# Expert weights in units of 2 MB with 16 KB pieces, a ring of 11 places, and the gather in four column groups folded by a stacked identity

## The diff under test

A unit of expert weights becomes 2 MB: four neighbouring rows of the matrix a partition, which are 16 KB in a row in memory, against two rows and 8 KB. The ring has 11 places of 2 MB, as many bytes as before; its last place is made of the residual stream's tile and of the first quarter of w_out. The order of units is gate, up, gate, up, down, down. The gather puts each half row of each of the two token chunks into a column group of its own, and a matmul with a stacked identity (`fold`) adds the two chunks as it turns the rows, where two transposes stood. The first loads take other waits, since a place is now twice as large.

```diff
@@ -47,10 +47,11 @@
 
 MAX_PASSES = E + SEQ * TOP_K // SLOTS - 1
 TABLE = MAX_PASSES + 1
-UNITS = 12
-RING = 20
-PLACES = RING + 2
-UNIT = 2 * F
+UNITS = 6
+PLACES = 11
+HALF = 2 * F
+UNIT = 4 * F
+ROWS = 4
 MOST = SEQ // SLOTS
 NOT_ROUTED = -16384.0
 
...
@@ -114,6 +116,7 @@
     c[:, C_NUM:C_NUM + TABLE] = np.arange(TABLE)
     c[:, C_FULL:C_FULL + MOST] = np.arange(MOST) * SLOTS
     c[:, C_FULL] = -1.0
+    c[:, C_FOLD:C_FOLD + 2 * SLOTS] = np.tile(np.eye(2 * SLOTS), (TC, 1))
     pos = np.arange(SEQ)
 
     def angles(at, dim):
...
@@ -148,15 +151,17 @@
             return ctx.enter_context(nc.semaphore(name))
 
 
-        ring = sb("ring", [P, RING * UNIT])
-        wout_a = sb("wout_a", [P, KC - 2, D])
-        acc = sb("acc", [P, TC, D])
+        ring = sb("ring", [P, (PLACES - 1) * UNIT])
+        late = sb("late", [P, UNIT])
+        acc = late[:, 0:HALF].rearrange("p (c d) -> p c d", c=TC)
+        wout_first = late[:, HALF:2 * HALF].rearrange("p (k n) -> p k n", n=D)
+        wout_a = sb("wout_a", [P, KC - 4, D])
         xs = sb("xs", [P, TC, D])
 
         def in_place(u, at, *dims):
 
             n = int(np.prod(dims))
-            v = ring[:, u * UNIT + at:u * UNIT + at + n]
+            v = ring[:, u * HALF + at:u * HALF + at + n]
             if len(dims) == 1:
                 return v
             if len(dims) == 2:
...
@@ -275,19 +281,15 @@
 
         def place(n):
 
-            if n < 15:
+            if n < PLACES - 1:
                 return ring[:, n * UNIT:(n + 1) * UNIT]
-            if n == 15:
-                return wo_flat[:, 0:UNIT]
-            if n < PLACES - 1:
-                return ring[:, (n - 1) * UNIT:n * UNIT]
-            return acc[:, :, :].rearrange("p c d -> p (c d)")
+            return late[:, :]
 
         def unit(e, u):
             return place((e * UNITS + u) % PLACES)
 
         def w_in_unit(u):
-            return place(4 + u)
+            return ring[:, (4 + u) * HALF:(5 + u) * HALF]
 
 
         x_in = [sem(f"x_in{c}") for c in range(TC)]
...
@@ -360,26 +362,27 @@
 
         block = ctx.enter_context(nc.Block())
 
-        def in_twos_out(t):
-
-            return t.rearrange("r (j k p) -> r j k p", k=2, p=P)
-
-        def in_twos(t):
-
-            return t.rearrange("r (j p k) -> r j k p", k=2, p=P)
+        def by_row_out(t):
+
+            return t.rearrange("r (k p) -> r k p", k=ROWS)
+
+        def by_row(t):
+
+            return t.rearrange("r (p k) -> r k p", k=ROWS)
 
         def rows_of(b, m):
 
-            return b[:, m // 2 * 2 * P:(m // 2 + 1) * 2 * P].rearrange("e (p k) -> e k p", k=2)[:, m % 2, :]
-
-        w_by_unit = [(w, 2 * j) for j in range(4) for w in (w_gate, w_up)] + [(w_down, 2 * j) for j in range(4)]
+            return b[:, m // ROWS * ROWS * P:(m // ROWS + 1) * ROWS * P]\
+                .rearrange("e (p k) -> e k p", k=ROWS)[:, m % ROWS, :]
+
+        w_by_unit = [(w_gate, 0), (w_up, 0), (w_gate, ROWS), (w_up, ROWS), (w_down, 0), (w_down, ROWS)]
 
         def load_unit(sp, e, u):
 
 
             w, k = w_by_unit[u]
-            sp.dma_start(unit(e, u).rearrange("p (k n) -> p k n", k=2),
-                         w[0, e, k * P:(k + 2) * P, :].rearrange("(p k) n -> p k n", p=P)).then_inc(unit_in[u], 16)
+            sp.dma_start(unit(e, u).rearrange("p (k n) -> p k n", k=ROWS),
+                         w[0, e, k * P:(k + ROWS) * P, :].rearrange("(p k) n -> p k n", p=P)).then_inc(unit_in[u], 16)
 
 
         @block.sync
...
@@ -397,28 +400,28 @@
                 if u0 == 0:
                     sp.dma_start(cst[:, P:], consts[:, P:]).then_inc(cst_in, 16)
             for i in range(4):
-                sp.dma_start(wout_a[:, 2 * i:2 * i + 2, :] if i < 3 else wout_b,
+                sp.dma_start((wout_first, wout_a[:, 0:2, :], wout_a[:, 2:4, :], wout_b)[i],
                              w_out[0, 2 * i * P:2 * (i + 1) * P, :]
                              .rearrange("(k p) n -> p k n", p=P)).then_inc(wout_in[i], 16)
-            for u in range(4):
-                load_unit(sp, 0, u)
-            for g, (_, _, width, u0) in enumerate(PROJ):
-                sp.wait_ge(proj_done, 2 * g + 2)
-                for j in range(KC * width // UNIT):
-                    e, u = divmod(4 + u0 + j, UNITS)
-                    if e:
-                        sp.wait_ge(unit_in[u], 16 * e)
-                    load_unit(sp, e, u)
-
-            for n, (done, value) in enumerate(((qk_turned, 7), (qk_turned, 7), (oproj_done, 4), (pv_done, len(PAIRS)),
-                                               (oproj_done, 8), (logits_done, 1), (logits_done, 1), (r_step, R_PSUM),
-                                               (residual_done, 1))):
-                e, u = divmod(13 + n, UNITS)
-                sp.wait_ge(done, value)
-                if done is residual_done:
-                    sp.wait_ge(xs_done, TC)
-                sp.wait_ge(unit_in[u], 16 * e)
+            def load_early(n, *waits):
+                e, u = divmod(n, UNITS)
+                for done, value in waits:
+                    sp.wait_ge(done, value)
+                if e:
+                    sp.wait_ge(unit_in[u], 16 * e)
                 load_unit(sp, e, u)
+
+            load_early(0)
+            load_early(1)
+            load_early(2, (proj_done, 2))
+            load_early(3, (proj_done, 6))
+            load_early(4, (proj_done, 8))
+            load_early(5, (proj_done, 10))
+            load_early(6, (qk_turned, 7))
+            load_early(7, (pv_done, len(PAIRS)))
+            load_early(8, (oproj_done, 8), (logits_done, 1))
+            load_early(9, (r_step, R_PSUM))
+            load_early(10, (residual_done, 1), (xs_done, TC))
             sp.wait_ge(tab_ready, 1)
 
             freed, upto = -1, None
...
@@ -593,13 +596,13 @@
 
             def rows_out(n):
                 act.wait_ge(gathered, n)
-                act.activation(in_twos_out(xrow), in_twos(banks[X_BANK][:, 0:256]), ACT.Copy).then_inc(xrow_ready, 1)
+                act.activation(by_row_out(xrow), by_row(banks[X_BANK][:, :]), ACT.Copy).then_inc(xrow_ready, 1)
 
             def one_pass(p, first):
-                act.wait_ge(unit_used[7], p + 1)
+                act.wait_ge(unit_used[3], p + 1)
                 if not first:
                     act.wait_ge(gu_turned, p)
-                act.activation(in_twos_out(gurow), in_twos(banks[ROWS_BANK][:, :]), ACT.Copy).then_inc(gurow_ready, 1)
+                act.activation(by_row_out(gurow), by_row(banks[ROWS_BANK][:, :]), ACT.Copy).then_inc(gurow_ready, 1)
                 if first:
                     act.wait_ge(biases_done, 1)
                     act.dma_start(bd, b_down[0].rearrange("e (j n) -> e j n", j=2)).then_inc(bd_in, 16)
...
@@ -829,54 +833,53 @@
 
                 pe.wait_ge(S_ready, n)
                 for c in range(TC):
-                    for q in range(4):
-                        last = pe.matmul(banks[X_BANK][q * SLOTS:(q + 1) * SLOTS, 0:256], S[:, c, :],
-                                         xs[:, c, q * 256:(q + 1) * 256], start=(c == 0), stop=(c == TC - 1))
+                    for j in range(2):
+                        q = 2 * c + j
+                        last = pe.matmul(banks[X_BANK][q * SLOTS:(q + 1) * SLOTS, :], S[:, c, :],
+                                         xs[:, c, j * 512:(j + 1) * 512], start=True, stop=True)
                 last.then_inc(gathered, 1)
 
             def turn_x(n):
 
                 pe.wait_ge(xrow_ready, n)
-                for m in range(2):
-                    last = pe.transpose(banks[X_BANK][:, 256 + m * P:256 + (m + 1) * P], xrow[:, m * P:(m + 1) * P], ident)
+                for kk in range(ROWS):
+                    last = pe.matmul(banks[X_BANK][:, kk * 2 * SLOTS:(kk + 1) * 2 * SLOTS], xrow[:, kk * P:(kk + 1) * P],
+                                     fold, start=True, stop=True)
                 last.then_inc(xrow_turned, 1)
 
             def gates_and_ups(e):
 
-                for j in range(4):
+                for j in range(2):
                     for u in (2 * j, 2 * j + 1):
                         pe.wait_ge(unit_in[u], 16 * e + 16)
-                    for kk in range(2):
-                        k = 2 * j + kk
-                        x_k = xT[:, kk * P + j * SLOTS:kk * P + (j + 1) * SLOTS]
+                    for kk in range(ROWS):
+                        x_k = xT[:, (2 * kk + j) * SLOTS:(2 * kk + j + 1) * SLOTS]
                         for side in range(2):
                             for half in range(2):
                                 at = kk * F + half * 512
                                 q = 2 * side + half
                                 last = pe.matmul(banks[ROWS_BANK][q * SLOTS:(q + 1) * SLOTS, :], x_k,
                                                  unit(e, 2 * j + side)[:, at:at + 512],
-                                                 start=(k == 0), stop=(k == KC - 1))
-                            if kk == 1:
```

(72 more changed lines are left out.)

## The program it belongs to

```python
for l in range(DEPTH):
    hn = rms_norm(x, attn_norm[l])
    proj = hn @ w_in[l]
    ...   # grid attention and dilated window attention, 8 heads each
    mix = jnp.concatenate([rms_norm(oa, out_norm_a[l]), rms_norm(ob, out_norm_b[l])], axis=-1)
    x = x + mix @ w_out[l]
    hf = rms_norm(x, ffn_norm[l]).reshape(B * S, D)
    y = moe_ffn(hf, ...)
    x = x + y.reshape(B, S, D).astype(x.dtype)
return rms_norm(x, final_norm)

# moe_ffn: top 4 of 32, softmax over the four; then for the tokens xb of expert e
g = xb @ w_gate[e] + b_gate[e]
u = xb @ w_up[e] + b_up[e]
g = jnp.minimum(g, SWIGLU_LIMIT)
u = jnp.clip(u, -SWIGLU_LIMIT, SWIGLU_LIMIT)
act = (u + 1.0) * (g * jax.nn.sigmoid(SWIGLU_ALPHA * g))
(act @ w_down[e] + b_down[e]) * wts[:, None]
```

## Baseline

| | us or share |
|---|---|
| three runs | 1107.73, 1112.02, 1112.86; median 1112.02 |
| profiled execution, its own time | 1112.04 |
| its span | 1110.2 |
| TensorE matmul busy | 920.1 (83%) |
| VectorE, ScalarE busy | 225.9, 152.8 |
| DMA: moved, mean rate | 421.13 MB, 379 GB/s |
| chain that ended last: TensorE, DMA, SyncE's queue | 51%, 25%, 13% |

### Profiler output for the unedited kernel

The page is one execution under the profiler, slowest core; times in us unless marked ns, Lnnn a source line. Parts: engine busy times, 40 slices in busy tenths (PEclk is TensorE's granted clock), DMA queues, the critical chain, the costliest instruction groups (busy, mean ns, idle before and its releaser), DMA issues.

```text
span 1110.2 us, 17184 instructions
## 1 busy us (share of the span) xinstructions
PE 920.1 (83%) x6829; PEld 338.5 (30%) x6829; DVE 225.9 (20%) x681; ACT 152.8 (14%) x356; POOL 13.8 (1%) x35
## 2 busy tenths in 40 slices
PE   7999989999998898665669999999978666666996
PEld 4565554333332332121113233333322111111332
DVE  3245441112221211111111222112212110111221
ACT  1223211111111111000001111111101000000111
POOL 1100000000000000000000000000000000000000
PEclk9999987999999999889889999999999877887999
DMA  9964238969999999999999999999999999999995
GB/s 323 410 252 152 86 143 358 420 269 423 422 421 420 422 421 422 421 420 422 421 421 416 409 411 412 398 396 421 421 421 421 421 421 422 422 421 421 421 421 208
DMA packets 64378, 421.13 MB, mean 379 GB/s; under 512 B 8012, under 2 KB 9192, under 8 KB 15176
## 3 DMA queue, kind: packets, MB, share of 16 engines
q1 hardware_dynamic: 62656, 419.77, 91.9%
q10 hardware_dynamic: 1672, 0.62, 0.2%
HBM read 419.32 MB, written 1.05 MB: 379 GB/s over the span
## 4 chain that ended last, share of the span: by engine, by line
PE 51%; DMA 25%; SPq 13%; DVE 6%; ACT 2%; issue 2%; DVEq 0%; ACTq 0%; POOL 0%
DMA ring<-w_up 20%; PE bank L856 19%; SPq L381 13%; PE bank L872 10%; PE sums L902 6%; PE bank L673 4%; DMA acc<-w_up 3%; DMA wout_a<-w_up 2%; DVE wout_a L1236 2%; PE sums L673 2%; PE bank L885 2%; PE bank L739 2%; DVE wout_a L1250 1%; DVE wout_a L1245 1%; ACT wout_a L612 1%
## 5 line engine op out<-in xcount | busy, mean ns | idle before, releaser
L856 PE MATMUL bank<-ring,wout_a 128*32 128x512 f32 x2792 | 390.0, 655 | 113.4 <-DMA ring<-w_up 92.7
L856 PEld LDWEIGHTS bank<-ring,wout_a 128*32 128x32 f32 x2792 | 102.0, 116 | 389.6 <-issue 386.0
L1236 DVE TENSOR_TENSOR wout_a<-bank,qT_a 128x512 f32<-128x512 f32 x48 | 33.2, 692 | 741.6 <-PE bank L885 741.6
L872 PE MATMUL bank<-ring,wout_a 128*32 128x512 f32 x1424 | 165.4, 596 | 16.2 <-DVE wout_a L1250 16.1
L902 PE MATMUL sums<-wout_a 64*128 64x512 f32 x384 | 96.1, 619 | 0.8 <-ACT wout_a L615 0.8
L602 ACT ACTIVATE wout_a<-bank 128x512 f32<-128x512 f32 x48 | 28.7, 597 | 474.6 <-PE bank L856 474.6
L872 PEld LDWEIGHTS bank<-ring,wout_a 128*32 128x32 f32 x1424 | 40.6, 109 | 107.6 <-issue 72.0
L615 ACT ACTIVATE wout_a<-bank 128x512 f32<-128x512 f32 x48 | 28.7, 597 | 220.5 <-PE bank L872 220.5
L833 PE MATMUL bank<-xs,wout_a 128*32 128x256 f32 x784 | 54.2, 395 | 1.6 <-DVE wout_a L1205 1.6
L902 PEld LDWEIGHTS sums<-wout_a 64*128 64x128 f32 x384 | 33.5, 188 | 67.0 <-issue 67.0
L841 PE MATMUL bank<-cst,wout_a 128*128 128x128 f32 x98 | 21.7, 303 | 34.1 <-ACT wout_a L596 34.1
(11 more groups left out here) (186 smaller groups left out, 545.5 us busy)
## 6 DMA issues: line engine op xcount, KB each, us to landing
ring<-w_gate SPq DMA_DIRECT2D x128, 1024.0 KB, 26.0
ring<-w_down SPq DMA_DIRECT2D x117, 1024.0 KB, 26.0
ring<-w_up SPq DMA_DIRECT2D x105, 1024.0 KB, 26.4
acc<-w_up SPq DMA_DIRECT2D x12, 1024.0 KB, 26.1
wout_a<-w_up SPq DMA_DIRECT2D x11, 1024.0 KB, 26.7
ring<-w_in SPq DMA_DIRECT2D x9, 1024.0 KB, 14.3
wout_a<-w_down SPq DMA_DIRECT2D x6, 1024.0 KB, 24.4
acc<-w_down SPq DMA_DIRECT2D x5, 1024.0 KB, 26.4
```

Of the source, the lines that this page charges most:

```text
L856: last = pe.matmul(banks[ROWS_BANK][q * SLOTS:(q + 1) * SLOTS, :], x_k, unit(e, 2 * j + side)[:, at:at + 512], start=(k == 0), stop=(k == ...
L872: last = pe.matmul(banks[Y_BANK][q * SLOTS:(q + 1) * SLOTS, :], act_t[:, act_at(k):act_at(k) + SLOTS], unit(e, u)[:, at:at + 512], start=( ...
L1236: dve.tensor_tensor(gu.rearrange("p (b s) -> p b s", s=SLOTS), banks[TURNED_BANK][:, :].rearrange("p (b s) -> p b s", s=SLOTS), bias_p[:, ...
```

## A guess before measuring

Transfers at about 422 GB/s were taken to bound some 630 us and TensorE roughly 19 passes; 15 us of costs less 9 us of gain gave +6 us, shaded to +3, so 1115 us, range 1102 to 1127.

## On the chip

Change in run time: +1.4%.

| | before | after |
|---|---|---|
| median of the runs | 1111.82 us | 1126.8 us (1126.22 to 1127.18) |
| ratio | | 1.0136, 95% interval 1.0121 to 1.0150 |
| span of the profiled execution | 1110.2 us | 1125.2 us |

What follows compares the result with a forecast made beforehand.

Steps and rivals of the forecast that it cites:

- the direction: Whole kernel: predicted slower at 1115 us; chances 0.40 slower, 0.35 within 0.5%, 0.25 faster.
- Faster transfers: Over some 630 us bound by transfers: 16 KB pieces run at an estimated 427 GB/s, 1.4% more, gaining 9 us.
- The longer pass: Copy and fold before the downs: about 0.4 us more a pass, counted over roughly 19 passes that TensorE binds, 8 us.
- The 8 us that were forecast: Cost of about 0.4 us a pass over the roughly 19 passes that TensorE binds; nothing where transfers bind.
- The rest after a landing: After an expert's last w_up, at the end and before 600 us: 32 instead of 16 instructions remain, 1.9 us more each.
- The late return of places: Where the ring is full: it gets its first place back about 1.7 us later, twice.
- The shading: Whole kernel: +6 us lowered to +3, since slack in the middle stretch may hide part of the cost.
- The sum: Whole kernel: 15 us of costs less 9 us of gain, +6 us.
- 15 us were forecast: All costs together: 8 us for longer passes and some 7 us for coarser units.
- the gain: Stretches bound by transfers: longer pieces save 9 us over some 630 us.

## Looking back

### Why the direction was right and the size was not

**The main cause.** The kernel became 1.36% slower (15 us) through two costs of about equal size (10.6 and 9.6 us, each made alone), of which the faster transfers return 8.7 us. (1) Each pass is 0.48 us longer, 16.18 us instead of 15.70, since a copy of 0.59 us and a fold of 1.10 us now stand before the down matmuls, where a copy of 0.36 us and transposes of 0.44 us ended before the activation did. With that alone on the kernel before, it took 1119.8 us, ratio 1.0095. (2) With 2 MB units TensorE starts later after each landing. With the units alone the kernel took 1120.9 us, ratio 1.0086; with 1 MB units and only the waits of 2 MB units it took 1120.0 us, ratio 1.0071. Against this, putting the 16 KB pieces back to 8 KB made the changed kernel 0.78% slower (1135.4 us). 0.95 + 0.86 - 0.78 is 1.03%; of the remaining 0.33% the strided weight loads of the bias matmuls may be 0.2% (ratio 1.0115 without them), which the intervals don't separate.

**Faster transfers: right.** From 388 GB/s for 2 KB and 422 for 8 KB pieces a fixed cost of 9 ns a piece was worked out, and from it 427 GB/s for 16 KB and 9 us. The trace has 428, and the runs 8.7 us. With units of 2 MB in 8 KB pieces the rate was 422, so the piece gives it. The Trainium skill, page "DMA: Bandwidth & Descriptors", section "Why small descriptors are slow (HBM only)", has a fixed overhead of about 3 cycles a packet, which moves in beats of 32 bytes; by that alone, with a piece as one packet, an estimate of the gain from 8 KB to 16 KB is 0.6%. The trace has 1.4 to 1.7%, and the measurement decides.

**The longer pass: right in size, wrong in how often it counts.** 0.4 us a pass was forecast, and 0.48 measured. But it was charged to some 19 passes, 5 early, 9 in the middle and 5 late, after a look at the windows in which the transfers fell back. The passes followed one by one show 33 intervals at TensorE's pace: 9, 4, 14, 2 and 4. Then again not every one reaches the end: of 33 x 0.48 = 16 us the fold alone left 10.6 us by its ratio (5.2 us in its traced execution, the fastest of five), since a wait for a landing swallows what TensorE lost before it, as long as the transfers did not rest longer meanwhile. The 8 us that were forecast came near only because one error stood against the other.

**The rest after a landing: counted in instructions, not in time.** 16 more instructions were priced at the full clock, 1.9 us. Measured with the units alone were 5.3 to 6.4 us for the 32, against 1.9 us for 16 before: 3.4 to 4.5 us more. At the full clock the 32 took 3.64 us, so 1.7 us of it are the instructions and the rest is the clock: behind a unit of 2 MB TensorE has rested for 3.7 to 6.6 us, and the granted clock was 0.50, the lower of the two levels, as the matmuls began. In the traces of the changed kernel, of the one with the units alone and of the one that only waits as for units of 2 MB, the 32 took 4.9 us or more behind every rest of over 3 us. In the kernel before the clock stood at either level behind a landing (16 took 3.64 and 1.92 us behind two rests of 1.34 us in a row), and ahead of the last passes it was back at the full one. How much of the clock's share would stay if the landings came at other times, no run here separates. The Trainium skill, page "TensorE: Matmul & The Clock Gate", section "What's actually happening", says that the gate follows how busy the engine has been; the trace agrees (0.50 behind the rest, 1.00 some 6 us later).

**The late return of places: priced too high.** It was given 1.7 us twice. Places given back late, alone, changed the time by a ratio of 1.0012 (0.9997 to 1.0027), 1.3 us, and at most 3 us by that interval. The full ring comes more from the late start: between 392 and 396 us, where the transfers had held 420 GB/s, they fell to 303 with the waits of 2 MB units alone, to 397 with the late return alone, and to 178 with both.

**The shading: the step that failed in the total.** The sum was +6 us and was brought down to +3 because slack in the middle might hide costs. Slack did hide part of the longer pass with fine units: at pass 11 the fold on 1 MB units fell back from 3.4 to 0.5 us of delay. But in the changed kernel the late start took the room: the landing before pass 11 was 5.7 us late, after a delay of 8.8 us in pass 10, and the 32 instructions behind it took 5.17 us where 16 took 1.92, so pass 11 was 9.2 us late. The landing and the matmuls behind it, in the changed kernel and then, of the same matmuls, in the kernel before:

```profile
342.87 24.67 DMA ring<-w_up
...
367.68 5.17 PE bank L861 x32
```

```profile
362.02 1.92 PE L856 MATMUL bank<-ring,wout_a 128*32 128x512 f32 x16 [3.03 <-DMA ring<-w_up]
```

The two costs made alone, with what slack hides from them, came to 10.6 and 9.6 us, and all costs together to 24 us (the changed kernel with 8 KB pieces, ratio 1.0214), where 15 us were forecast; the gain was forecast as it came. 1126.8 us lies at the upper edge of the range of 1102 to 1127 us.

**What was missed.** The bias matmuls of the first pass. Their weights are read at a stride of four elements since the rows go by fours: 7.7 us for 32 matmuls, 3.8 us where the same weights are read as neighbours. The Trainium skill, page "SBUF — State Buffer", section "Door 1: The DMA port swizzle", says that SBUF lines are 16 bytes long and want two accesses each for full bandwidth. With float32 a stride of two has two in a line and a stride of four has one, and the trace agrees: 16 loads took 1.96 us at a stride of two and 3.80 us at four. The same paragraph gives 4 float32 as the stride that is free; here a stride of four was not, and the measurement decides.

### What to carry to other kernels

Before pricing a longer step, follow the passes one by one and count those that start as soon as the one before ends; then look at the next wait for a landing, which swallows the delay only if the transfers did not stop meanwhile. A longer piece buys rate (1.4 to 1.7% here); the larger unit that came with it costs a longer rest before, and more work after, each landing. Whether a long piece can be had with fine landings was not tried. A layout that makes pieces longer also reaches the gather, the turns and every strided read that has to match it, so price all of them.

### What the runs showed of the hardware

- The rate of transfers by piece: 388 GB/s at 2 KB, 421 to 422 at 8 KB in units of 1 MB and of 2 MB, 428 at 16 KB.
- After rests of 3.4 to 6.6 us 32 matmul instructions took 5.0 to 6.4 us at a granted clock that began at 0.50, and 3.64 us at the full clock after a rest of 1.7 us. In the kernel before, after two rests of 1.3 us in a row, 16 took 3.64 us and then 1.92 us.
- Weight loads of 32 x 128 float32, 16 of them: 1.86 us as neighbours, 1.96 us at a stride of two, 3.80 us at a stride of four elements.
- Eight matmul instructions of 64 columns with full weights took 1.10 us, two and a half times the 0.44 us of two transposes of 128 columns; their weight loads were busy for 0.97 us of it.
